# A hybrid decoder step: the page gathers of the attention stage without their waits for scores

## The diff under test

The wait of GpSimd for the scores of the heads is taken out, so that nothing stands between the sixteen requests. SyncE's loads of the branch weights keep their waits for `s_s`.

```diff
             def _(pool):
                 nc.clear_and_free_semaphores(finished_own)
                 for g in range(8):
-                    if g:
-                        pool.wait_ge(s_s, g)
                     rows = rows_of_page[:, g:g + 1]
                     pool.indirect_dma_start(out=lat[:, g, :], out_offset=None, in_=lat_rows,
                                             in_offset=bass.IndirectOffsetOnAxis(ap=rows, axis=0)).then_inc(s_lat, 16)
                     pool.indirect_dma_start(out=rop[:, g, :], out_offset=None, in_=rope_rows,
                                             in_offset=bass.IndirectOffsetOnAxis(ap=rows, axis=0)).then_inc(s_lat, 16)
```

## The program it belongs to

```python
def mla_sample(q_nope, q_pe, ckv, k_pe, lat_pool, rope_pool, page_table, w_uk, w_uv):
    past_lat = lat_pool[page_table].reshape(b, -1, KV_LORA)      # 4096 x 256 for each request
    past_rope = rope_pool[page_table].reshape(b, -1, A_ROPE)     # 4096 x 32
    q_lat = jnp.einsum('bthe,che->bthc', q_nope, w_uk)
    s_past = (einsum('bthc,bkc->bhtk', q_lat, past_lat) + einsum('bthr,bkr->bhtk', q_pe, past_rope)) * scale
    ...
    p = softmax(concatenate([s_past, s_new], axis=-1))
    o_lat = einsum('bhtk,bkc->bthc', p[..., :n_past], past_lat) + einsum('bhtk,bkc->bthc', p[..., n_past:], ckv)
```

## The kernel as it stood

| | us |
|---|---|
| median of 3 runs | 542.04 (541.89 to 543.91) |
| the profiled execution | 542.84, its slowest core's span 541.0 |
| spans of the eight cores | 531.0, 536.6, 536.1, 534.0, 535.6, 538.9, 541.0, 536.0 |
| mean granted clock of the cores | 0.965 to 0.97 |
| busy, slowest core: TensorE / VectorE / ScalarE / GpSimd | 495.3 / 315.0 / 209.1 / 115.0 |
| gathers (the software queue): bytes, packets | 4.72 MB, 1,408 |

### Profiler output for the unedited kernel

One profiled execution on the slowest core, in us unless ns is written; L12 is line 12 of the kernel. 1 busy time (PEld: TensorE's weight loads), 2 busy tenths in 40 slices (PEclk: granted clock), 3 DMA queues, 4 the chain that ended last, 5 costly groups with the idle time before them and its releaser, 6 DMA issues. The chain is left out here.

```text
span 541.0 us, 8608 instructions; the slowest of 8 cores (531.0 to 541.0 us)
## 1 busy us (share of the span) xinstructions
PE 495.3 (92%) x3635; PEld 442.5 (82%) x3635; DVE 315.0 (58%) x401; ACT 209.1 (39%) x311; POOL 115.0 (21%) x79
## 2 busy tenths in 40 slices
PE   4999999999999998778987999998999798999975
PEld 2888899999999997767977998897976467668864
DVE  4892400365333336598999997398725663343733
ACT  5852320122111116376743455284425423221542
POOL 0660071133000002140044530002004430001830
PEclk9999999999999999897996999998999899999978
DMA  8840052113100000896464566376505753801601
GB/s 225 292 130 22 1 156 73 45 41 123 74 39 0 1 1 0 269 294 218 166 233 157 164 213 214 113 225 193 148 0 176 262 171 86 280 1 32 244 0 42
DMA packets 23768, 69.32 MB, mean 128 GB/s; under 512 B 3153, under 2 KB 5489, under 8 KB 23601
## 3 DMA queue, kind: packets, MB, share of 16 engines
q1 hardware_dynamic: 22034, 63.53, 36.5%
q0 software_dynamic: 1408, 4.72, 2.7%
q10 hardware_dynamic: 288, 0.52, 0.3%
HBM read 65.42 MB, written 2.29 MB: 125 GB/s over the span
## 5 line engine op out<-in xcount | busy, mean ns | idle before, releaser
L236 DVE TENSOR_TENSOR own_weights_low<-sb,own_weights_high 128x1024 bf16<-128x1024 f32 x56 | 71.8, 1321 | 10.8 <-ACT own_weights_high L232 5.5
L232 ACT CAST own_weights_high<-sb 128x1024 fp32r<-128x1024 f32 x56 | 57.4, 1045 | 47.0 <-PE ps L1069 35.2
L1062 PE MATMUL ps<-own_h_parts,own_weights_high 128*128 128x272 f32 x384 | 62.5, 306 | 5.0 <-ACT own_weights_high L232 2.9
L1062 PEld LDWEIGHTS ps<-own_h_parts,own_weights_high 128*128 128x128 f32 x384 | 52.9, 197 | 6.5 <-issue 4.7
L552 PE MATMUL ps<-h_high,weights_high 128*128 128x344 f32 x264 | 44.0, 322 | 0.6 <-DVE sb L462 0.6
L552 PE MATMUL ps<-h_low,weights_high 128*128 128x344 f32 x264 | 43.5, 320 | 0.0
L384 ACT ACTIVATE sb<-sb 128x1032 f32<-128x1032 f32 x8 | 8.5, 1067 | 88.4 <-DVE sb L462 88.4
L552 PEld LDWEIGHTS ps<-h_high,weights_high 128*128 128x128 f32 x264 | 41.7, 188 | 0.9 <-DVE sb L462 0.8
L552 PEld LDWEIGHTS ps<-h_low,weights_high 128*128 128x128 f32 x264 | 42.0, 188 | 0.0
L552 PE MATMUL ps<-h_high,weights_low 128*128 128x344 f32 x240 | 39.6, 320 | 0.0
L462 DVE TENSOR_TENSOR sb<-ps,sb 128x1032 f32<-128x1032 f32 x8 | 9.9, 1233 | 48.7 <-PE ps L552 48.7
(11 more groups left out here) (319 smaller groups left out, 945.9 us busy)
## 6 DMA issues: line engine op xcount, KB each, us to landing
sb<-w_own SPq DMA_DIRECT2D x48, 512.0 KB, 4.7
raw_weights<-w_all SPq DMA_DIRECT2D x14, 512.0 KB, 3.8
sb<-w_branch SPq DMA_DIRECT2D x24, 256.0 KB, 6.4
sb<-w_mem SPq DMA_DIRECT2D x8, 512.0 KB, 8.4
sb<-w_out SPq DMA_DIRECT2D x8, 512.0 KB, 7.8
tokens<-x_t SPq DMA_DIRECT2D x7, 516.0 KB, 11.4
raw_weights<-w_own SPq DMA_DIRECT2D x3, 512.0 KB, 3.4
sb<-w_uq SPq DMA_DIRECT2D x3, 512.0 KB, 6.2
```

Source lines behind the costliest of these rows:

```text
L232: nc.scalar.copy(ownHigh[k % PARTS], ring[k % RING]).then_inc(s_ohi, 1)
L236: engine.tensor_tensor(ownLow[k % PARTS], ring[k % RING], ownHigh[k % PARTS].bitcast(F32), ALU.subtract)\
L1062: nc.tensor.matmul(out, ownHigh[k % PARTS][:, c, :], hParts[:, c, :], start=c == 0, stop=False, skip_group_check=True)
```

## Timing with the edit

Change in run time: +1.7%.

The changed kernel takes 554.1 us (median of 6, 550.5 to 556.29) against 542.64 us of the kernel before (median of 6). The ratio is 1.0166, 95% interval 1.0138 to 1.0193: a loss clear of the noise, though under 2%. The ratio compares undisturbed executions alone (of the changed kernel those of 552.71 and 550.5 us), and as on the chip of the last two experiments two cores came to the attention stage about 20 us late at a lower clock, with the kernel before as slow there (median 557.6 us), only the attention stage is read from those two runs. The profiled execution took 552.71 us, its slowest core's span 550.9 us.

A forecast was written before the change was run, and what follows sets the result against it. The prediction took TensorE, with VectorE and ScalarE between its matmuls, to pace the attention stage. It summed 542.0 - 0 (removed waits off the path) + 0.5 (longer hold) = 542.5 us, range 540.3 to 545.5.

The forecast's parts named there:

- no reader needs the gathers earlier: Attention stage: the first reader starts at 455.51 us without a wait, 15 us after the last request; 0 us gained.
- the sixteen requests would take some 20 us from 411 us: GpSimd in the attention stage: without waits, 16 x 1.25 = 20 us of requests, from 411 to about 431 us.
- the waits hold nothing back except the last three pairs: GpSimd's gathers: five pairs already go back to back; only the last three wait, up to 5.16 us.
- the full DMA engines cause the hold of 3.07 us seen before: Attention stage, 420 to 430 us: VectorE's 3.07 us remote wait read as work held up by DMA engines 90% busy.
- The term of the sum: Attention stage, 420 to 430 us: traffic moved forward lengthens the hold, about 0.5 us added.
- The chance of slower, 0.26: Whole kernel: slower by over 0.5%, chance 0.26; strongest case, the hold grows by 3.7 us of traffic, about 545.7 us.
- the upper end, 545.5 us: Whole kernel: top of the predicted range of 540.3 to 545.5 us.

The follow-up runs named there:

- the last two experiments: Changed kernel with only nine of the sixteen requests, median 558.55 us; changed kernel with two small GpSimd fills ahead of each request, median 563.8 us.
- branch weights late: Changed kernel with SyncE's first branch weights waiting for six heads' scores instead of one; ratio to the kernel before 1.0202 (1.0139 to 1.0266).

## Looking back

### Why the prediction was wrong

The main cause: while GpSimd makes a close row of gather requests (one every 1.2 us, 0.27 us apart), engines on four of the eight cores learn late that what they wait for is done, and the waits for scores used to cut that row short. On core 5, the slowest after the change, VectorE stood still for 13.62 us behind a row of sixteen requests, waiting for the count of a TensorE product that was already finished; behind a row of eight it had waited 3.32 us for the same count. TensorE and ScalarE then waited for VectorE. That core's attention stage went from 44.57 to 55.93 us, and the kernel from 542.64 to 554.1 us (ratio 1.0166, 1.0138 to 1.0193).

- That no reader needs the gathers earlier: right. The first reader started without a wait in both kernels; nothing was gained there.
- That the sixteen requests would take some 20 us from 411 us: right, 411.41 to 430.82 us.
- That the waits hold nothing back except the last three pairs: wrong, in a way that the trace before already hinted at. On core 5 before, the ninth request was 2.29 us late although its scores were finished at 420.74 us: the trace has their count at 422.68 us, next to the one that VectorE waited for, at 422.61 us. So the wait was a brake: counts late, requests stop, and 2 us later the counts come through. The prediction read core 6 alone, where ten requests went out without a pause. With the wait put back on the last three pairs alone the kernel was still 0.66% slower (0.36 to 0.97%), with a row of ten and a hold of 6.35 us.
- That the full DMA engines cause the hold of 3.07 us seen before: wrong, and this is the step that failed. With rows of 1 KB instead of 4 KB VectorE stood still for 11.4 us at 84 GB/s and DMA engines 32% busy, and the kernel was 2.2% slower than before. With only nine requests, for 90% of the bytes, the hold ended 2.2 us after the row, while the data still filled the DMA engines. The trace before had the counterexample, a window of the projections on its slowest core in which the DMA engines are 96% busy and TensorE works without a gap:

```profile
360.00:370.00 10.00, 10.00 (x105) 9.46 (x103) 9.93 (x11) 6.71 (x9) 0.00 (x0) 1.00 0.96 322
```

- The term of the sum: I added 0.5 us for a longer hold, at most 3.7 us from the traffic that moves forward. The stage of core 5 grew by 11.36 us. VectorE's hold grew by 13.62 - 3.32 = 10.3 us of it. The rest goes with TensorE's clock: after standing still for 13.4 us it worked at a granted 0.50, its 1.2 GHz level, between 430 and 440 us. The eight transposes behind the hold took 1.94 us, 1.12 us before the change, and the scores after them 2.96 us instead of 2.71; the same transposes took 1.04 us later, at the 2.4 GHz level.
- The chance of slower, 0.26, and the upper end, 545.5 us, came from that wrong cause: they price the hold by the bytes that move, and what it went with on this core was the length of the row.

On core 5 the hold follows the row, not the bytes: in every row of the table VectorE waits for the same count, and it comes 0.4 to 2.6 us after the row's end. The run with nine requests is of core 1 on another chip:

| kernel | requests in the close row | row ends, us | VectorE released, us | held, us |
|---|---|---|---|---|
| before | 8 | 420.64 | 422.63 | 3.32 |
| nine requests | 9 | 420.44 | 422.66 | 4.76 |
| last three pairs wait | 10 | 422.14 | 424.72 | 6.35 |
| branch weights late | 16 | 425.94 | 426.35 | 11.44 |
| rows of 1 KB | 16 | 425.38 | 425.74 | 11.41 |
| after | 16 | 430.82 | 433.42 | 13.62 |

The other cores are less simple. Core 7 had two holds after the change: VectorE came free at 422.81 us, 3.4 us before its row ended, and ScalarE only at 430.17 us, 4.0 us behind it. Cores 4 and 6 made the same row of sixteen, but VectorE never stood still there for more than 4.16 and 3.60 us, and the stage took 46.3 and 46.4 us. Cores 0 to 3 made it too and lost nothing (40.4 us). So a row alone does not make a hold, and its length alone does not set it.

Not settled is what in a request does it. Completions, the counts that the DMA engines add when a gather's data is there, are not enough alone: with nine requests they went on for 7 us after VectorE was free. Descriptors were not told apart from GpSimd's other work. A rival that no run excludes is the recording of the trace itself. Sixteen gathers complete with 256 counts on their semaphore; after the change the traces of cores 0 to 3 have 252 to 256 of them, those of cores 4 to 7 only 34 to 85 (142 to 165 before the change, 199 to 223 on cores 0 to 3 of the other chip with requests spaced by fills). So records go missing just where counts come late, and whether both have one cause is open.

The Trainium skill, "Perfetto Trace Analysis", section "DMA Instruction — SWDGE (GPSIMD)", says that the reported end of such a request is the end of writing descriptors, not of moving data; this trace agrees, as the last request ended at 430.82 us and 216 packets of the gathers' queue, 0.68 MB, moved after that. So a row of requests in the timeline shows when descriptors are written, and not when data moves.

### What to carry to other kernels

A wait that no reader needs may still pace something: before removing one, look at what the engine behind it will do back to back, and whether other engines already show unexplained holds while it does so. Look at more than one core: the slowest core before had a row of ten requests and a hold of 3.07 us, core 5 a request that its wait had already stopped. A hold "released by something remote" next to busy DMA engines is not yet a hold by traffic: look up when the awaited work ended, look for a stretch with full DMA engines and no hold, and for what else runs at that time. Gathers requested by GpSimd beside work whose steps wait for one another can be broken up by waits of their own; here, letting at most two pairs be outstanding, without any tie to the scores, took 0.9955 (0.9927 to 0.9982) of the time of the kernel before.

### What the runs showed of the hardware that was not expected

- While GpSimd made gather requests 0.27 us apart, VectorE of core 5 waited 11 to 14 us for the count of a product that was finished, with TensorE and ScalarE idle behind it. On core 6 TensorE was slowed inside a run of matmuls without semaphores as well (one instruction per 0.7 us).
- Only half of the chip's cores are touched: 4 to 7 (stages of 45.6 to 55.9 us after the change or with smaller rows, against 40.4 us on cores 0 to 3), and 0 to 3 on the chip of the runs with nine and with spaced requests (41.7 to 47.4 us with nine, against 40.4 us). Why is open.
- Small fills by GpSimd stretch VectorE's scaling of a 128 x 1024 tile from 0.75 us to as much as 2.33 us (core 7 of the run with spaced requests); beside requests alone it took at most 0.96 us.
